# Adding up the softmax exponentials on GpSimd instead of VectorE

### What does this kernel compute?

```python
def attend(q, K, V, Fq, Fk, q_pos, k_pos):
    ...
    def block(args):
        qblk, fblk, pblk = args
        s = jnp.einsum('bqhd,bkhd->bhqk', qblk, K, preferred_element_type=jnp.float32) * scale
        s = s + fblk[..., None] - fkT
        mask = k_pos[None, :] <= pblk[:, None]
        s = jnp.where(mask[None, None], s, -jnp.inf)
        p = jax.nn.softmax(s, axis=-1)
        return jnp.einsum('bhqk,bkhd->bqhd', p.astype(V.dtype), V)
    ...
def layer(x, ...):
    h = rmsnorm(x, norm_g)
    proj = jnp.einsum('btd,de->bte', h, w_in)
    ...   # pool branch a, attention branch b, convolution branch c, each with its SiLU gate
    mixed = jnp.concatenate([a, b, c.astype(h.dtype)], axis=-1)
    x_out = x + jnp.einsum('bte,ed->btd', mixed, w_out).astype(x.dtype)
```

### What does the change do?

The additions into `s_acc` are issued on GpSimd, in the same order and with the same shapes; each waits for the one before it. The wait for the exponentials moves along with them. VectorE gets a wait for the sums of pair p-2 before it overwrites that pair's score buffer.

```diff
@@ gpsimd: do(what, n)
+                elif what == "sum":
+                    p, b = n
+                    pool.wait_ge(exp_done, NBLK * p + b + 1)
+                    if p and b == 0:
+                        pool.wait_ge(sum_turn, p)
+                    tiles = block_part(p, b)
+                    low, high = tiles[:, :, 0:2, :], tiles[:, :, 2:4, :]
+                    kept = s_acc[:, :, :, BQ * b:NOWN]
+                    if b == 0:
+                        steps.link(pool.tensor_tensor(kept, low, high, ALU.add))
+                    else:
+                        steps.link(pool.tensor_tensor(kept, kept, low, ALU.add))
+                        steps.link(pool.tensor_tensor(kept, kept, high, ALU.add))
+                elif what == "sums":
+                    pool.tensor_tensor(s_acc[:, :, 0, :], s_acc[:, :, 0, :], s_acc[:, :, 1, :], ALU.add).then_inc(sums_done, 1)
@@ vector: scores_out(p, f)
                     if p >= 2:
                         dve.wait_ge(pv_mm, p - 1)
+                        dve.wait_ge(sums_done, p - 1)
@@ vector: do(what, n)
-                elif what == "sum":
-                    p, b = n
-                    dve.wait_ge(exp_done, NBLK * p + b + 1)
-                    if p and b == 0:
-                        dve.wait_ge(sum_turn, p)
-                    gather(s_acc, p, b, ALU.add).then_inc(added, 1)
-                    dve.wait_ge(added, NBLK * p + b + 1)
-                elif what == "sums":
-                    dve.tensor_tensor(s_acc[:, :, 0, :], s_acc[:, :, 0, :], s_acc[:, :, 1, :], ALU.add).then_inc(sums_done, 1)
```

More of the change, by code:

```diff
@@ L356, in encoder_layer @@
         mb_done, mb_turn, mx_done, mx_mm = sem("maxima_done"), sem("maxima_turned"), sem("maxima_reduced"), sem("maxima_spread")
-        shifted, exp_done, added, sums_done = sem("scores_shifted"), sem("exp_done"), sem("block_sums_added"), sem("sums_done")
+        shifted, exp_done, sums_done = sem("scores_shifted"), sem("exp_done"), sem("sums_done")
         pv_mm, sum_turn, rec_done, rec_mm = sem("outputs_multiplied"), sem("sums_turned"), sem("sums_inverted"), sem("sums_spread")
```

### Where does the old version spend its time?

One profiled execution on the slowest core, in us unless ns is written; L12 is line 12 of the kernel. 1 busy time (PEld: TensorE's weight loads), 2 busy tenths in 40 slices (PEclk: granted clock), 3 DMA queues, 4 the chain that ended last, 5 costly groups with the idle time before them and its releaser, 6 DMA issues.

```text
span 509.8 us, 9405 instructions; the slowest of 8 cores (499.7 to 509.8 us)
## 1 busy us (share of the span) xinstructions
PE 432.2 (85%) x3424; PEld 399.9 (78%) x3424; DVE 261.5 (51%) x455; ACT 209.8 (41%) x404; POOL 71.9 (14%) x85
## 2 busy tenths in 40 slices
PE   0699899999999999998999899797557584675987
PEld 0699899999999999998989889686436354454977
DVE  1926414171635141404538867454676576685752
ACT  5643351524642425224242534512365285282510
POOL 1000023111022020222338750000000000000000
PEclk9989999999999999999899989978568775685989
DMA  7930202020202020045343744702400200002002
GB/s 200 314 121 1 84 1 84 0 84 2 84 1 84 1 84 1 1 156 145 126 129 95 208 155 132 161 0 80 170 1 0 84 1 1 1 2 87 2 1 87
DMA packets 19804, 37.86 MB, mean 74 GB/s; under 512 B 4488, under 2 KB 13224, under 8 KB 19248
## 3 DMA queue, kind: packets, MB, share of 16 engines
q1 hardware_dynamic: 19760, 37.27, 23.8%
HBM read 34.99 MB, written 2.27 MB: 73 GB/s over the span
## 4 chain that ended last, share of the span: by engine, by line
PE 69%; DVE 14%; ACT 7%; issue 7%; DMA 2%; DVEq 1%; ACTq 0%; SPq 0%
PE banks L1236 19%; PE banks L1238 18%; PE banks L1237 18%; PE banks L1448 4%; PE banks L1291 2%; ACT t L878 2%; DVE t L1198 2%; PE banks L1283 2%; ACT t L859 1%; DVE slab_lo L951 1%; DMA slab_raw<-ws 1%; DVE m_b L1008 1%; PE banks L1498 1%; DVE s_acc L1009 1%; DVE s_acc L1008 1%
## 5 line engine op out<-in xcount | busy, mean ns | idle before, releaser
L1236 PE MATMUL banks<-x_hi,wk_hi 128*128 128x256 f32 (+1 forms) x256 | 75.8, 296 | 16.3 <-DVE wk_lo L936 16.3
L1236 PE MATMUL banks<-wv_hi,x_hi 128*128 128x260 f32 (+1 forms) x272 | 78.2, 287 | 0.0
L1238 PE MATMUL banks<-wv_hi,x_lo 128*128 128x260 f32 (+1 forms) x272 | 77.0, 283 | 0.0
L1237 PE MATMUL banks<-wv_lo,x_hi 128*128 128x260 f32 (+1 forms) x272 | 76.7, 282 | 0.0
L902 DVE TENSOR_REDUCE x_ss<-x_sq 128x256 f32<-128x1024 f32 (+1 forms) x15 | 29.5, 1970 | 86.5 <-ACT x_sq L715 86.5
L1238 PE MATMUL banks<-x_hi,wk_lo 128*128 128x256 f32 (+1 forms) x256 | 73.5, 287 | 0.0
L1237 PE MATMUL banks<-x_lo,wk_hi 128*128 128x256 f32 (+1 forms) x256 | 73.5, 287 | 0.0
L951 DVE TENSOR_TENSOR slab_lo<-slab_raw,slab_hi 128x1024 fp32r<-128x1024 f32 x36 | 44.2, 1244 | 37.5 <-ACT slab_hi L748 37.3
L878 ACT ACTIVATE t<-banks,neg_f,rk 128x192 f32<-128x192 f32 (+3 forms) x100 | 39.7, 478 | 56.5 <-PE banks L1450 56.5
L1236 PEld LDWEIGHTS banks<-x_hi,wk_hi 128*128 128x128 f32 x256 | 49.9, 195 | 16.3 <-issue 16.3
L1236 PE MATMUL banks<-e_hi,slab_hi 128*128 128x272 f32 (+1 forms) x160 | 53.4, 334 | 0.2 <-ACT ag L794 0.2
(11 more groups left out here) (234 smaller groups left out, 817.4 us busy)
## 6 DMA issues: line engine op xcount, KB each, us to landing
slab_raw<-ws SPq DMA_DIRECT2D x20, 512.0 KB, 4.6
x_raw<-xg SPq DMA_DIRECT2D x7, 1024.0 KB, 5.5
slab_raw<-wo SPq DMA_DIRECT2D x8, 512.0 KB, 4.2
wv_raw<-wv SPq DMA_DIRECT2D x2, 1040.0 KB, 13.7
wk_raw<-wk SPq DMA_DIRECT2D x4, 512.0 KB, 9.7
slab_raw<-ck SPq DMA_DIRECT2D x4, 512.0 KB, 4.0
slab_raw<-cv SPq DMA_DIRECT2D x4, 512.0 KB, 3.5
e_raw<-xe SPq DMA_DIRECT2D x1, 1600.0 KB, 8.8
```

Of the source, the lines that this page charges most:

```text
L1236: pe.matmul(out, hi, rhi, start=first, stop=False)
L1237: pe.matmul(out, hi, rlo, start=False, stop=False)
L1238: return pe.matmul(out, lo, rhi, start=False, stop=last)
```

### What were the times without the change?

| | us |
|---|---|
| median of 3 runs | 513.84 (512.04 to 517.04) |
| profiled execution | 511.31 |
| span of its slowest core | 509.8 |
| TensorE busy | 432.2 (85% of the span) |
| VectorE busy | 261.5 (51%) |
| ScalarE busy | 209.8 (41%) |
| GpSimd busy | 71.9 (14%) |

### Did it help?

Run time went up by 1.6%.

The changed kernel took 522.97 us in the median of 4 runs (521.12 to 523.92). The ratio to the kernel before is 1.0164, with a 95% interval of 1.0091 to 1.0237, so about 8 us slower. Executions in which one die of the chip ran at a lower granted clock and longer than the other (such as one of before, 536.08 us) are left out of all times and ratios here. In a second comparison the changed kernel took 522.1 us, ratio 1.0155 (1.0118 to 1.0192). The profiled execution took 523.62 us, its slowest core 522.1 us.

The account below looks back on a forecast made before the run. The prediction took the kernel to be bound by a chain hopping between engines, through the completion of each pair's sums. Three pairs at 1.5 us later and nothing for the last made about 4 us slower: 517 us, range 506 to 529 us.

Parts of the forecast that it names:

- The chain runs through the moment at which the sums are complete: Between engines: the moment a pair's sums are complete sets the following pair's maxima; VectorE's freed 6.1 us is not waited for.
- The eight additions cost 9.4 us undisturbed: GpSimd, per pair: 4,608 elements at 1.7 ns plus 0.2 us per instruction; 10.5 us with hand-over, 13 to 15 disturbed.
- They may start some 2 us earlier: Start of a pair's additions: some 2 us earlier, no longer queued behind VectorE's shifts and maxima.
- 1.5 us later in each of the first three pairs: End of the sums, first three pairs: taken as 1.5 us later, between 3 us earlier and 2 us later.
- In the last pair the earlier start cancels the slower engine: End of the sums, last pair: earlier start about cancels slower GpSimd, so no loss was counted.
- The sum, 4 us: Whole kernel: 3 x 1.5, about 4 us slower, giving 517 us.
- The other side: GpSimd undisturbed beside VectorE: each pair's sums about 2 us earlier, 507 us; chance of over 1% faster 0.22.

### Why the time came out 8 us slower, and where the prediction was right or wrong

The main cause: every pair's sums are complete 1.0 to 1.8 us later (70.0 us became 75.8 us over the four pairs, from a pair's first shift to its last addition, mean of eight cores), and TensorE, which needs them ahead of its next work, waits 15.4 us instead of 9.2 us for them on the slowest core (13.4 instead of 9.0 us in the mean). They are later because GpSimd's string, the eight additions of a pair that wait for one another, is 14 to 15 us long: 12.4 us by its own pace, and 1.5 to 2.7 us by collisions with VectorE's instructions that read two operands in SBUF. In the first three pairs pace alone would not have made the sums late: with the maxima that VectorE takes beside the string left out there, and a first addition that was 0.47 us cheaper in each of the four pairs (some 1.9 us in all), the string took 12.0 to 12.2 us, the sums of these pairs were about level with before, and the kernel took 513.8 us against 512.9 us of before.

- *The chain runs through the moment at which the sums are complete, and VectorE's freed time is not what it waits for.* Right. With most of the additions left out the kernel took 504.3 us. With GpSimd adding only the early half, off the chain, it took 511.7 us against 512.9 us of before in the same comparison. VectorE's busy time fell from 261.5 to 244.6 us in the changed kernel, and no stretch behind the sums got shorter for it.
- *The eight additions cost 9.4 us undisturbed, 10.5 us with hand-overs, 13 to 15 us disturbed.* The end of this was right (13.8 to 15.1 us), its composition was not, and that the two misses cancelled was luck: the pace was 1.9 us slower than estimated, and the disturbance added 1.5 to 2.7 us instead of 2.5 to 4.5 us. The estimate of 1.7 ns per element came from one addition of 376 elements and one of 30; the additions here took 1.81 us for 768 and 2.37 us for 1,024 elements, 2.2 ns per further element. Undisturbed they sum to 11.2 us, 12.4 us with the gaps. The Trainium skill, "GPSIMD Engine Reference", section 3.1, gives a float add of two operands as 1.96 times as long on GpSimd as on VectorE, measured at 2,048 elements; the trace agrees (2.37 against 1.22 us at 1,024 elements, 1.94).
- *They may start some 2 us earlier.* Nearly right for the second and third pair, where the first addition began 4.5 us after the pair's first shift instead of 6.1 us. In the first pair it began 0.4 us earlier (5.7 instead of 6.1 us), since it needs the exponentials of the first block and VectorE had hardly kept it waiting; in the last pair 4.5 us earlier (4.5 instead of 9.0 us).
- *1.5 us later in each of the first three pairs, as VectorE's maxima run beside the additions.* Right: 1.5, 1.0 and 1.4 us in the mean of the cores. The figure was a choice between 3 us earlier and 2 us later.
- *In the last pair the earlier start cancels the slower engine.* Wrong: the sums were 1.8 us later. The start was 4.5 us earlier, but the string took 15.1 us where VectorE's had taken 8.8 us. VectorE's weight splits beside it (two operands in SBUF) stretched additions of 1.81 and 1.27 us to as much as 2.59 and 2.33 us.
- *The sum, 4 us.* Three times 1.5 us are 4.5 us, which would have given 518 us and not 517 us; either is about half of the 8 us measured. Missing are the last pair and the clock: after a longer wait the same matmuls ran at the lower of TensorE's two levels for longer, with a mean granted clock of 0.70 instead of 0.92 in the last stretch, which grew from 20.4 to 23.5 us. With throw-away products keeping TensorE busy ahead of the wait, in both kernels, the change costs 1.1% instead of 1.55%: the clock is an estimated 2.4 of the 8 us.
- *The other side: undisturbed, the sums end 2 us earlier and the kernel takes 507 us.* This condition was nearly made, by leaving VectorE's maxima out in three pairs, and gave sums about level with before and 513.8 us. In the first three pairs VectorE's string had taken 12.0, 11.2 and 10.7 us; one of 12.4 us that starts 0.4 to 1.6 us earlier wins nearly nothing.

The time of 517 us was forecast on the right side and the range of 506 to 529 us holds the 523.0 us, but that range also held a gain, and half of the loss was not in the sum.

What stays open: how much the collisions make in the last pair, where the splits were not taken away (an estimate from the figures above: 4.5 us to the start and 12.4 us undisturbed give 16.9 us, where before took 17.8 us, so without them the sums would not be late there either), and the exact share of the clock, whose 2.4 us are within the noise of the two ratios.

### What carries over to other kernels?

That an engine is in use for only 14% of the time does not make it a place for work that another stage waits for. Here GpSimd did the additions at half the pace and collided with VectorE: compare the length of the string on the new engine, collisions included, with the time from its inputs to its consumer, not busy shares. Giving GpSimd only the part whose inputs are ready early, and leaving the last additions on VectorE, kept the time (511.7 us against 512.9 us) where moving all of it cost 8 us. And a wait of TensorE costs twice, once as idle time and once in the clock of the matmuls behind it.

### What was not expected of the hardware?

- VectorE and GpSimd take turns by whole instructions when both read two operands from SBUF. An addition of 1.27 us took 1.81 us, and a maximum of 0.96 us took 1.85 us: started at 388.30 us, it ended at 390.15 us, 0.82 us after the addition in its way had ended (389.33 us), which is nearly its whole length alone. The Trainium skill, "SBUF — State Buffer", section "SBUF: two separate sides", describes the pair of ports that the two share as an exclusive lock held for the whole instruction; the trace agrees. VectorE's shifts, with one operand in PSUM, did not disturb it: the first addition took 2.37 us beside them, and 2.37 us is also the shortest of the four pairs' first additions:

```profile
377.19 3.47 DVE L1214 TENSOR_TENSOR t<-t,banks 128x1536 f32<-128x1536 f32 x3
379.57 2.37 POOL L700 TENSOR_TENSOR s_acc<-t 128x1024 f32<-128x1024 f32 x1 [78.46 <-ACT t L874]
```

- Throw-away products ahead of TensorE's wait, about 2.2 us of them in each of the first three pairs and 1.1 us in the last, made the kernel before 0.8% faster (508.9 us, ratio 0.9922, 0.9892 to 0.9953): its mean granted clock behind the last sums rose from 0.92 to 1.00, and that stretch shrank from 20.4 to 19.0 us on the slowest cores.
